# Expert items of 128 rows and at most 32 more, the 32 in float32 column strips, in place of 64 more in split float32r

### Which function is being tuned?

```python
D_MODEL = D_FF = 1024; SEQ = 1024; N_EXPERTS = 32; TOP_K = 4
logits = (u @ router_w + router_b)
top_vals, top_idx = lax.top_k(logits, TOP_K)
gates = jax.nn.softmax(top_vals, axis=-1)
...
def expert_block(args):          # rows tok of one expert e
    tok, e = args
    xb = u[tok]
    gu = xb @ w_gu[e] + b_gu[e]                       # 1024 -> 2048
    gate = jnp.minimum(gu[:, :D_FF], SWIGLU_LIMIT)
    up = jnp.clip(gu[:, D_FF:], -SWIGLU_LIMIT, SWIGLU_LIMIT)
    act = (up + 1) * gate * jax.nn.sigmoid(SWIGLU_ALPHA * gate)
    return act @ w_down[e] + b_down[e]                # 1024 -> 1024
...
h = h + sum over a row's 4 experts of gate * expert(row); return rms_norm(h, final_g)
```

### What does the change do?

The second block has at most 32 rows (`SUB`), and an expert that has 161 to 192 rows left now gets one item of 128 rows and one more item for the rest. The 32 rows are not split: VectorE turns them in 32x32 blocks, and TensorE multiplies them in float32 with the raw chunks. The weight columns of a chunk are divided into four strips of 128; strip q's sums go to partitions 32q to 32q+31, and the host lays out the columns of gate, up and down for that. The gate and up products of the 32 rows follow each group of the 128 rows; their down products stand in two halves behind the last product of the item. A raw buffer is now free only when VectorE has made its low part and, in an item with a strip, TensorE has used it for the 32 rows as well. The 128 rows always take the path that items of one block took before. The down rows of the 32 are scattered as quarters of rows.

```diff
+SUB = P // 4
...
-            dve.scalar_tensor_tensor(out=few, in0=b, scalar=float(P + HALF_ROWS), in1=a, op0=ALU.is_le, op1=ALU.mult).then_inc(items, 1)
+            dve.scalar_tensor_tensor(out=few, in0=b, scalar=float(P + SUB), in1=a, op0=ALU.is_le, op1=ALU.mult).then_inc(items, 1)
...
-            def chunk(i, e, ch):
+            def chunk(i, e, ch, both, before):
                 sp.wait_ge(*low_done(i, ch - RAW))
+                sp.wait_ge(sub_made.sem, sub_made.at(before, 0) + both * ((ch - RAW) // 2 + 1))
                 sp.dma_start(raw[ch % RAW][:, :, :], k.d["w_experts"][ds(e, 1), ch % CH].rearrange("o p k n -> (o p) k n")
                              ).then_inc(raw_loaded[ch % RAW].sem, 16)
...
+            def sub_gate_up(i, g):
+                if g == 0:
+                    pe.wait_ge(x2_turned.sem, x2_turned.at(i, 1))
+                if g < 2:
+                    pe.wait_ge(sub_acts.sem, sub_acts.at(i, 0))
+                    pe.wait_ge(y2_read.sem, y2_read.at(i, 0))
+                else:
+                    pe.wait_ge(sub_acts.sem, sub_acts.at(i, 5 * (g - 1)))
                 out = acc[g % 2][1]
...
+                for q in range(4):
+                    pe.matmul(out[strip(q), 0:P], sel_sub, bias_sub[:, g * 512 + q * P:g * 512 + (q + 1) * P], start=True, stop=False)
+                for n in range(KT):
+                    w = raw[(2 * g + n // 4) % RAW]
+                    for q in range(4):
+                        last = pe.matmul(out[strip(q), 0:P], x2T[:, n, :], w[:, n % 4, q * P:(q + 1) * P],
+                                         start=False, stop=n == KT - 1)
+                last.then_inc(sub_made.sem, 1)
+
+            def sub_down(i, half):
+                pe.wait_ge(sub_acts.sem, sub_acts.at(i, 20 if half else 13))
+                for s in range(2):
+                    w, out = raw[(8 + 2 * half + s) % RAW], y2_sums[s]
+                    for n in range(4 * half, 4 * half + 4):
+                        for q in range(4):
+                            last = pe.matmul(out[strip(q), 0:P], a2T[:, n, :], w[:, n % 4, q * P:(q + 1) * P],
+                                             start=n == 0, stop=n == KT - 1)
+                last.then_inc(sub_made.sem, 1)
...
             def item(i, blocks):
                 pe.wait_ge(x_low.sem, x_low.at(i, 0))
+                pe.wait_ge(sel_ready.sem, sel_ready.at(i, 1))
+                for ch in range(8):
+                    products(i, ch)
+                    if ch % 2 == 1:
+                        if ch >= 3:
+                            turn_act(i, (ch - 3) // 2)
+                        if blocks == 2:
+                            sub_gate_up(i, ch // 2)
+                pe.wait_ge(a_low.sem, a_low.at(i, 2))
+                products(i, 8)
+                turn_next(i)
+                products(i, 9)
+                turn_act(i, 3)
+                products(i, 10)
+                products(i, 11)
                 if blocks == 2:
...
+                    for half in range(2):
+                        sub_down(i, half)
...
             def item(i, blocks):
                 if blocks == 2:
-                    low_second(i)
+                    before = subs_ahead(dve, i)
+                    turn_sub(i, before)
...
-                    swiglu(i, g, blocks)
...
+                    swiglu(i, g)
+                    if blocks == 2 and g > 0:
+                        sub_act(i, g - 1)
                     low(i, 2 * g + 5)
+                    if blocks == 2:
+                        sub_clamp(i, before, g)
                     if g < 3:
-                        low_act(i, g, blocks)
-                low_act(i, 3, blocks)
+                        low_act(i, g)
+                low_act(i, 3)
+                if blocks == 2:
+                    sub_act(i, 3)
                 low_next(i)
                 low(i, CH)
                 low(i, CH + 1)
...
                 low(i, CH + 2)
                 if blocks == 2:
-                    out_second(i, 1)
+                    sub_out(i, before)
```

More of the change, by code:

```diff
@@ L94, in constants @@
             "eps": np.full((P, 1), EPS, f),
+            "quarter": (p[:, None] // SUB).astype(f),
         },
@@ L1373, in mix_and_route @@
     k.chain, k.e_ready, k.pairs_sent, k.slot_ready, k.scattered = chain, e_ready, pairs_sent, slot_ready, scattered
+    k.list_made = items
     PER = 2 * 14 + 1
@@ L2016, in gather @@
 def gather(k, pool, b, index):
-    rows = slice(0, P) if b == 0 else slice(0, HALF_ROWS)
+    rows, places, most = (k.xg[0], k.u2_dram, SEQ) if b == 0 else (k.x2, k.u2_quarters, 4 * SEQ)
     pool.indirect_dma_start(
-        out=k.xg[b][rows, :], out_offset=None, in_=k.u2_dram,
+        out=rows[:, :], out_offset=None, in_=places,
         in_offset=bass.IndirectOffsetOnAxis(ap=index.bitcast(U32), axis=0),
[L2022 to L2031, removed]
+        bounds_check=most - 1, oob_is_err=False).then_inc(k.xg_loaded[b].sem, 16)
 def experts(nc, k):
     S = k.steps
-    H = HALF_ROWS
     raw_loaded = k.raw_loaded
@@ L2076, in experts @@
         mine = sb("pairs_mine", [P, 2, 2], I32)
[L2077 to L2084, removed]
-        ah, al = sb("ah", [P, KT, P], F32R), sb("al", [P, KT, P], F32R)
[L2086 to L2096, removed]
+        places = sb("places_next", [P, 1], I32)
+        xg, x2 = k.xg, k.x2
+        by_tile = xg[0].rearrange("p (m n) -> p n m", n=KT)
+        begin_at(nc, c, "xh", *STATIONARY)
+        xh, xl = sb("xh", [P, KT, P], F32R), sb("xl", [P, KT, P], F32R)
+        ah, al = sb("ah", [P, KT, P], F32R), sb("al", [P, KT, P], F32R)
+        sel = sb("sel", [P, P], F32R)
+        x2T, a2T = k.x2T, k.a2T
+        sel_sub, bias_sub = sel[:, 0:SUB].bitcast(F32), bias[:, :].bitcast(F32)
+        kinds, run = sb("kinds", [1, ITEMS]), sb("kinds_run", [1, ITEMS])
+        subs = sb("subs_ahead", [1, ITEMS + 1], I32)
+        tg = sb("tg", [P, 256])
+        uc = sb("uc", [P, 256])
+        av = [sb(f"av{p}", [P, 256]) for p in range(2)]
+        tg2 = sb("tg2", [P, 64])
+        uc2 = sb("uc2", [P, 64])
+        av2 = sb("av2", [P, 64])
+        y = sb("y", [P, D_MODEL])
+        y2 = sb("y2", [P, 2, P])
         acc = [[k.sums[:, 2 * s + b, :] for b in range(2)] for s in range(2)]
@@ L2100, in experts @@
         turned = a_ps[:, 0, :].rearrange("p (a b) -> p a b", b=P)
-        pairs = {(1, 0): k.sums[:, 2:4, :], (1, 1): a_ps[:, :, :],
-                 (2, 0): k.sums[:, 0:2, :], (2, 1): x_ps[:, :, :].rearrange("p (a n) b -> p a (n b)", a=2),
-                 (3, 0): k.sums[:, 2:4, :], (3, 1): a_ps[:, :, :]}
+        y2_sums = acc[0][1], a_ps[:, 1, :]
         block = c.enter_context(nc.Block(no_gpsimd_drain=True))
         count = lambda eng: eng.value_load(k.items[0:1, 3 * ITEMS:3 * ITEMS + 1], min_val=1, max_val=ITEMS - 2)
-        gate = lambda rows, b: mine[rows, b, 1:2].bitcast(F32)
+        kind = lambda eng, i: eng.value_load(k.items[0:1, ds(i + 2 * ITEMS, 1)], min_val=0, max_val=1)
+        subs_ahead = lambda eng, i: eng.value_load(subs[0:1, ds(i, 1)], min_val=0, max_val=ITEMS)
+        gate = lambda b: mine[:, b, 1:2].bitcast(F32)
+        strip = lambda q: slice(q * SUB, q * SUB + SUB)
         def low_done(i, ch):
@@ L2182, in _ @@
                 fetch(pool, slot_of(pool, i + 2))
-                both = pool.value_load(k.items[0:1, ds(i + 2 * ITEMS, 1)], min_val=0, max_val=1)
+                both = kind(pool, i)
                 def y_made():
@@ L2197, in _ @@
                     y_made()
-                    add(0, slice(0, P), 16)
-                    add(1, slice(0, H), 16)
+                    add(0, 16)
+                    pool.wait_ge(y2_read.sem, y2_read.at(i, 1))
+                    pool.sem_inc(k.passed, 1)
+                    add(1, 64)
                 with pool.Else():
                     y_made()
-                    add(0, slice(0, P), 32)
+                    add(0, 80)
             for b in range(2):
                 pool.wait_ge(xg_loaded[b].sem, xg_loaded[b].at(items, 16))
-                pool.wait_ge(idx_loaded[b].sem, idx_loaded[b].at(items, 16))
-            pool.wait_ge(y_stored.sem, y_stored.at(items, 32))
+                pool.wait_ge(idx_loaded[b].sem, idx_loaded[b].at(items, idx_loaded[b].per))
+            pool.wait_ge(y_stored.sem, y_stored.at(items, 80))
             pool.sem_inc(k.passed, 1)
@@ L2210, in per_item @@
             with eng.Fori(0, items) as i:
-                both = eng.value_load(k.items[0:1, ds(i + 2 * ITEMS, 1)], min_val=0, max_val=1)
+                both = kind(eng, i)
                 with eng.If(both > 0):
@@ L2226, in turn_next, with turn_act, biases, products @@
                 pe.wait_ge(xg_loaded[0].sem, xg_loaded[0].at(i, 32))
-                turn(0)
-            def turn_act(i, g, blocks):
+                turn()
+            def turn_act(i, g):
                 pe.wait_ge(act_ready.sem, act_ready.at(i, g + 1))
                 pe.wait_ge(a_low.sem, a_low.at(i, g))
```

(148 more changed lines are left out.)

331 lines of the change are left out of this document (96 added, 235 removed).

### What does the profiler show before the change?

The page is one execution under the profiler, slowest core; times in us unless marked ns, Lnnn a source line. Parts: engine busy times, 40 slices in busy tenths (PEclk is TensorE's granted clock), DMA queues, the critical chain, the costliest instruction groups (busy, mean ns, idle before and its releaser), DMA issues. The chain is left out here.

```text
span 2175.3 us, 36057 instructions
## 1 busy us (share of the span) xinstructions
PE 2119.3 (97%) x11252; PEld 1797.3 (83%) x11253; DVE 1711.1 (79%) x2143; ACT 1375.7 (63%) x1761; POOL 409.8 (19%) x433
## 2 busy tenths in 40 slices
PE   7999999989979999999999999999999999999997
PEld 7987777768759998888888889988889998888884
DVE  5426767787788778879879878779987779998897
ACT  4324655654566666767767767567776657777675
POOL 0000000003331111312212212212221113231120
PEclk9999999999979999999999999999999999999997
DMA  4111101317887778979979969779996669998897
GB/s 165 45 49 35 53 32 53 102 48 191 213 277 288 240 247 301 361 261 365 362 256 376 359 244 343 240 264 366 382 364 248 251 231 348 373 367 317 293 371 284
DMA packets 106209, 541.95 MB, mean 249 GB/s; under 512 B 19077, under 2 KB 29830, under 8 KB 51242
## 3 DMA queue, kind: packets, MB, share of 16 engines
q1 hardware_dynamic: 87578, 502.81, 62.5%
q0 software_dynamic: 18576, 38.41, 7.3%
HBM read 516.46 MB, written 39.37 MB: 256 GB/s over the span
## 5 line engine op out<-in xcount | busy, mean ns | idle before, releaser
L2517 DVE TENSOR_TENSOR wl<-raw,wh 128x2048 fp32r<-128x2048 f32 x423 | 958.5, 2285 | 40.7 <-PE sums L2276 26.9
L2380 ACT ACTIVATE wh<-raw 128x2048 fp32r<-128x2048 f32 x425 | 805.2, 1912 | 124.8 <-DMA raw<-in_w_experts 41.9
L2260 PE MATMUL sums<-wh,xx 128*128 128x512 f32 x832 | 325.9, 392 | 0.0
L2259 PE MATMUL sums<-wl,xx 128*128 128x512 f32 x832 | 325.6, 391 | 0.0
L2258 PE MATMUL sums<-wh,xx 128*128 128x512 f32 x832 | 325.3, 391 | 0.0
L2191 POOL DMA_INDIRECT h_dram<-y,pairs_mine x47 | 122.9, 2614 | 761.7 <-DVE y L2613 408.6
L2258 PE MATMUL sums<-wh,al 128*128 128x512 f32 x560 | 226.7, 405 | 0.8 <-DVE al L2604 0.6
L2260 PE MATMUL sums<-wh,ah 128*128 128x512 f32 x560 | 219.1, 391 | 0.0
L2259 PE MATMUL sums<-wl,ah 128*128 128x512 f32 x560 | 218.3, 390 | 0.0
L2259 PEld LDWEIGHTS sums<-wl,xx 128*128 128x128 f32 x832 | 156.8, 188 | 34.1
L2260 PEld LDWEIGHTS sums<-wh,xx 128*128 128x128 f32 x832 | 156.7, 188 | 33.4
(11 more groups left out here) (422 smaller groups left out, 4161.6 us busy)
## 6 DMA issues: line engine op xcount, KB each, us to landing
raw<-in_w_experts SPq DMA_DIRECT2D x426, 1024.0 KB, 6.9
raw<-in_w_chan SPq DMA_DIRECT2D x20, 512.0 KB, 3.3
o_gate<-in_x SPq DMA_DIRECT2D x8, 512.0 KB, 5.4
raw<-in_w_out SPq DMA_DIRECT2D x8, 512.0 KB, 4.4
ht<-in_x SPq DMA_DIRECT2D x8, 512.0 KB, 6.0
h_dram<-ht SPq DMA_DIRECT2D x8, 512.0 KB, 7.6
u_dram<-ut SPq DMA_DIRECT2D x8, 512.0 KB, 9.5
h_all<-h_dram SPq DMA_DIRECT2D x8, 512.0 KB, 7.3
```

The source lines that it names most:

```text
L2259: pe.matmul(out, hi[:, n, :], w_lo[:, kk, :], start=False, stop=False)
L2260: last = pe.matmul(out, hi[:, n, :], w_hi[:, kk, :], start=False, stop=half == 1 and kk == 3)
L2380: nc.scalar.activation(wh[ch % HIGHS][:, :, :], raw[ch % RAW][:, :, :], ACT.Copy).then_inc(h_split.sem, 1)
L2517: dve.tensor_tensor(wl[ch % LOWS][:, :, :], raw[ch % RAW][:, :, :], wh[ch % HIGHS][:, :, :], ALU.subtract).then_inc(l_split.sem, 1)
```

### How fast was the old version?

| | before |
|---|---|
| time, median of 3 runs | 2183.87 us (2178.55 to 2186.2) |
| profiled execution, its own time | 2177.03 us |
| its span | 2175.3 us |
| PE busy | 2119.3 us (97%) |
| VectorE (DVE) busy | 1711.1 us (79%) |
| ScalarE (ACT) busy | 1375.7 us (63%) |
| weights of the experts | 426 issues of 1024 KB |
| DMA over the span | 541.95 MB, mean 249 GB/s |

### What did the forecast say?

TensorE was taken to set the pace, with DMA also busy throughout in one-block items. Removed 266 us, added 276 and moved 54 gave +64 us: 2248 us, 8 times in 10 between 2172 and 2350.

### What happened to the run time?

Change in run time: +9.3%.

| | before | after |
|---|---|---|
| time, median | 2181.7 us (2178.55 to 2186.2, 4 runs) | 2385.66 us (2381.05 to 2389.31, 4 runs) |
| span of the profiled execution | 2175.3 us | 2379.4 us |
| PE busy | 2119.3 us (97%) | 2150.0 us (90%) |
| granted clock, mean of the span | 0.983 | 0.950 |
| items | 35, 12 with a second block | 38, 9 with a strip block |

The ratio is 1.0932, 95% interval 1.0902 to 1.0962: the change costs 204 us, where the forecast had 64.

The account below looks back on a forecast made before the run.

Parts of the forecast that it names:

- the side: Whole kernel: slower than before at 0.81, faster 0.14, within 0.3% 0.05; sum +64 us.
- the wait for held buffers: Handover from the down piece's first half to the next item's chunks 2 and 3: 7 us of idle TensorE.
- The strip's own work: Per strip item, 52 quads of float32 matmuls of 128 columns at 0.3 us: 16 us in all.
- the prediction's lower bound: Strip matmuls: 0.22 us if four strips run side by side; strips overlapping fully, 12 us.
- What was removed: Second block's excess over an item of one block: 22.2 us, twelve times, 266 us saved.
- The longer list: Experts with 161 to 192 rows left need a further item: four guessed, 13 us each, 54 us.
- eight strips at 23 us: Strip items: 23 us each, 276 us added; each of four moved experts costs 36.4 less 23.

### Why the prediction had the side right and the size wrong

The main cause of the measured outcome is that the strips read the raw weight chunks and so hold their buffers. A raw buffer used to come free as soon as VectorE had made the low part of its chunk, ahead of TensorE; now, in an item with a strip, it comes free only when TensorE has multiplied the strip with it. With strips that multiply a resident tile instead (the true products of the 32 rows are left out by that) and no hold on the buffers, the kernel took 2178.87 us, against 2385.66 us for the changed kernel: 207 us, the whole loss. There are as many matmuls, items and scatters in both.

- **The step that failed is the wait for held buffers: one handover of 7 us an item, where it measured 23.** The prediction saw that the down piece holds the buffers of chunks 2 and 3 of the next item, that ScalarE copies these before it reads the down sums, and priced it at 7 us; TensorE idled 8.2 us there. It then stopped. The same rule holds for every group of gate and up: chunks 6 and 7 wait for the strip of group 0, and so on. The prediction put these at nothing. In the item that was read closely TensorE idled 4.6, 1.6, 2.0, 1.3 and 1.5 us more, 19 us in all, where it idled 1.2 us without the hold. At two of the stops the clock fell (below), and the same work kept TensorE busy 5.5 us longer. So, by the time from one item's scatter to the next, a strip cost 37.6 us with the hold and 14.8 us without it; the difference, nine times, is 205 us.
- **Both ends of the item take part.** With only the down strips freed (their true products left out) the kernel took 2299.98 us: 86 us of the 207, 9.6 us an item where 7 were priced. The other 121 us are left with the gate and up strips, to which the prediction gave no wait at all.
- **ScalarE's order is a part of the mechanism, not all of it.** With the silus and the down sums moved ahead of the copies that wait for chunks, and the buffers held as in the changed kernel, it took 2308.06 us, 78 us less. With the reads of the down sums alone moved ahead it took 2371.11 us, 15 us less, although TensorE had idled 8.2 us an item for them: the next item runs at the pace of the weight stream (DMA share 0.98), and, as the traces are read here, time in which no chunk could be asked for isn't made up there. Which share of the remaining 129 us is the stopped stream itself and which the high parts of the activations, which still stand behind two copies, no run told apart.
- **The strip's own work: the sum was right, the price of a step too high.** The prediction took 0.3 us for four side-by-side matmuls of 128 float32 columns, 16 us an item. Without the hold a strip added 14.8 us in all. But in the first half of the down piece, four steps of four matmuls take 0.90 us, 0.22 us a step, which was the prediction's lower bound; 52 steps at that are 12 us. Of the rest of the 14.8 us, 1.7 are a wait of TensorE behind the strips (15.5 us in nine waits in the kernel without the hold), which the prediction hadn't counted here. That the sum fits is in part luck. Each float32 matmul stands in the trace as two records. Here is the changed kernel's down piece, by TensorE's starts:

```profile
1204.29 1.08 PE L2290 MATMUL sums<-raw,a_turned 128*32 128x128 f32 x32
1205.19 1.06 PE L2290 MATMUL a_ps<-raw,a_turned 128*32 128x128 f32 x32
1206.06 1.06 PE L2290 MATMUL sums<-raw,a_turned 128*32 128x128 f32 x32
```

  The Trainium skill, in "TensorE: Matmul & The Clock Gate", section "Why this matters for your kernels", says that outputs at partitions 32j to 32j+31 let matmuls of 32 stationary columns run side by side, and gives 2.38 times for three. The trace agrees: a float32 matmul of 512 columns takes 892 ns, so one of 128 an estimated 0.22 us, and here four together take 0.22 us.
- **What was removed was sized about right.** The prediction took 22.2 us for each of the twelve second blocks, 266 us. By the scatters it was 21.5 us each, 258 us.
- **The longer list was guessed about right.** Four further items were guessed, three came. The kernel before, run with that list, took 2230.97 us, 47 us more than it did; that is three items more and three second blocks fewer.
- **Left out altogether: 14 us, once.** The first chunks of the loop stand behind a load that now waits for VectorE's section, and that for GpSimd's. This is read from the traces and wasn't tried alone.

The terms add up. The prediction had eight strips at 23 us and four more items at 36.4, less 266: 64 us. The traces have nine strips at 37.6, three more items at 35.85, less 258, and 16 us once: 204 us. Of the 140 us between them, 131 are the dearer strip (14.6 us, nine times).

The side was right for its reason. Without the 7 us the forecast sum would have been about 8 us, and without the hold the kernel took 0.9978 of the time before: it is the handover that makes the change slower, only three times as much of it as was priced.

Why the loss was invisible in the numbers that the prediction used: in the kernel before an item with a second block had the DMA engines busy for 0.73 of its time, which looked like room. It was room only as long as a chunk could be asked for while TensorE worked. With every buffer held until TensorE was through with the strip of its group, there was no chunk to ask for in between, and the DMA share fell to 0.51 in an item that waited for weights.

### What carries over to other kernels?

When a new reader is given to a ring of buffers, ask at every reuse of the ring, not only at the end of the loop body, how far ahead of the slowest reader the loads were issued and how far ahead they are now. Then ask what stands behind the first engine that waits for the load in its program order: here a 0.4 us silu, ready for 9 us, waited behind a copy. A low share of DMA in a stage is no reserve if the loads can't be issued in the part where the share is low.

### What was unexpected of the hardware?

TensorE's granted clock fell after the two longest stops, of 4.6 and 8.2 us: after it had worked 0.44 of the 5 us from 1158 to 1163, the granted clock was 0.50 in the next 5 us; after the idle 8 us from 1208 to 1216 it was 0.53 for 4 us. That is about the lower of the two levels, 1.2 GHz. Three matmuls of 512 columns in a row took 1.28 us from 1217.25 us on and 0.69 us from 1220.50 us on. After the stops of 1.3 to 2.0 us the granted clock stayed at 1.00. So the stops cost more than the time for which TensorE stood still: an item with a strip and the item behind it kept it busy for 90.0 us, and for 84.6 us with as many matmuls and without these stops.
